# Retention's output gate: turned and multiplied in the chunks, or kept feature-major and multiplied behind the turn back

### Which function is being tuned?

```python
def _retention(q, k, v, s0):
    ...
    def step(s, inp):
        qb, kb, vb = inp
        scores = jnp.einsum('bhik,bhjk->bhij', qb, kb) * decay
        o = jnp.einsum('bhij,bhjv->bhiv', scores, vb) + jnp.einsum('bhik,bhkv->bhiv', qb * q_dec, s)
        s = s * c_dec + jnp.einsum('bhjk,bhjv->bhkv', kb * k_dec, vb)
        return s, o
...
        o, ret_last = _retention(q, k, v, st_ret[l])
        o = _rmsnorm(o, w['ret_norm_g'][l]).astype(x.dtype).reshape(bsz, L, D_RET)
        y_b = jax.nn.silu(r_g) * o
...
        mix = jnp.concatenate([y_a, y_b, y_c], axis=-1)
        x = x + jnp.einsum('blm,md->bld', mix, w['w_out'][l])
```

### What does the change do?

The gate stays feature-major, and is multiplied in after the turn back:

- **PE.** `a_ret` turns only the two value tiles, and `tail` only the two value tiles of the sample columns. The first turn of a unit no longer waits for the gate.
- **ACT.** `copy_vg` copies 256 columns. `gates_on` (a table load for Silu and one Silu over 128x2064) stands behind the squares of chunk 3, ahead of the table load for Sqrt, for both units. `y_hi` of the retention units is a copy of `xt`, in SBUF, with all 1032 columns, and waits for the gated result.
- **DVE.** In the chunks the multiplication by the gate becomes a copy out of PSUM. In the tail the new `turn_back_gated` makes gain times turned output times gate, from PSUM into `xt`, in two small and two large instructions; behind both large ones follow the two subtractions `xt − y_hi`, each with both inputs in SBUF. The copy and the multiplication for the sample tokens become one copy.
- **SP.** Unit 5's gate load is issued in chunk 0 of unit 5, when unit 4's second gated half is written, where it was issued behind the sample turns of unit 4.
- Some semaphores get new names, which changes nothing else.

```diff
@@ SP
-                if u > 3:
+                if u == 4:
                     sp.wait_ge(*sg.after("ys_turned", u - 1))
                     step()
                     load_slots(u, 4, Z0[u], "gate_loaded")
@@
                 for c in range(NCH):
                     ended(PLAN[u][f"a{c}"])
                     ended(PLAN[u][f"b{c}"])
+                    if (u, c) == (5, 0):
+                        sp.wait_ge(*sg.after("y_gated", (4, 1)))
+                        step()
+                        load_slots(5, 4, Z0[5], "gate_loaded")
@@ PE, first_out_pieces
-                if k == 0:
-                    pe.wait_ge(*sg.after("y_hi", (u, 2)))
                 pe.wait_ge(*sg.after("y_hi", (u, k)))
@@ PE, a_ret
-                pe.wait_ge(*sg.after("gate_act", u))
...
-            for n, t in enumerate((xt(u)[:, 0, s], xt(u)[:, 1, s], pt[:, Z0[u], s], pt[:, Z0[u] + 1, s])):
+            for n, t in enumerate((xt(u)[:, 0, s], xt(u)[:, 1, s])):
                 nc.tensor.transpose(ps[:, 7, 128 * n:128 * n + 128], t, ident)
@@ PE, tail
             turned = [xt(u)[:, 0, d], xt(u)[:, 1, d]]
-            if u >= 4:
-                turned += [pt[:, Z0[u], d], pt[:, Z0[u] + 1, d]]
@@ ACT, copy_vg
-            af(vg(c), ps[:, 7, :], ACT.Identity).then_inc(*sg.on("vg_ready", (u, c)))
+            af(vg(c)[:, 0:256], ps[:, 7, 0:256], ACT.Identity).then_inc(*sg.on("vg_ready", (u, c)))
@@ ACT, tail
+            if u >= 4:
+                for j in range(2):
+                    act.wait_ge(*sg.after("y_gated", (u, j)))
+                    af(yh[:, j, :], xt(u)[:, j, :], ACT.Identity).then_inc(*sg.on("y_hi", (u, j)))
+                    if u == 4 and j == 0:
+                        next_mask()
+                return
@@ ACT, the loop over units 4 and 5
-                gates_on(u)
                 copy_vg(u, 0)
                 for c in range(NCH):
                     if c + 1 < NCH:
                         copy_vg(u, c + 1)
                     square_r(u, c)
                     if c == 3:
+                        gates_on(u)
                         root_table(u)
                         widen_values(u)
@@ DVE, b_work_r
-            dve.wait_ge(*sg.after("vg_ready", (u, c)))
...
-            v.tensor_tensor(xt(u)[:, :, cols(c)], heads(ps[:, 6, 0:256], 2), heads(vg(c)[:, 256:512], 2),
-                            ALU.mult).then_inc(*sg.on("o_gated", (u, c)))
+            v.tensor_copy(xt(u)[:, :, cols(c)], heads(ps[:, 6, 0:256], 2)).then_inc(*sg.on("o_gated", (u, c)))
@@ DVE, tail
-            if u < 4:
-                v.tensor_copy(s_y, ps[0:8, 6, 0:256]).then_inc(*sg.on("sy_ready", u))
-            else:
-                v.tensor_copy(s_g, ps[0:8, 6, 256:512]).then_inc(*line.step())
-                dve.wait_ge(*line.last())
-                v.tensor_tensor(s_y, ps[0:8, 6, 0:256], s_g, ALU.mult).then_inc(*sg.on("sy_ready", u))
+            v.tensor_copy(s_y, ps[0:8, 6, 0:256]).then_inc(*sg.on("sy_ready", u))
...
+            if u >= 4:
+                turn_back_gated(u, g, r)
+                return
@@ DVE, new
+        def turn_back_gated(u, g, r):
+            yh, yl = Y(u)
+            gate = pt[:, Z0[u]:Z0[u] + 2, :]
+            dve.wait_ge(*sg.after("gate_act", u))
+            dve.wait_ge(*sg.after("p_ready", r))
+            for j in range(2):
+                ins = stt(xt(u)[:, j, d], ps[:, r % NB, 8 * j:8 * j + 8], g[:, j:j + 1], gate[:, j, d],
+                          ALU.mult, ALU.mult)
+            ins.then_inc(*sg.on(f"p_free{r % NB}", r))
+            for j in range(2):
+                dve.wait_ge(*sg.after("turned", (u, j)))
+                stt(xt(u)[:, j, 0:SEQ].rearrange("p (a n) -> p a n", a=2), ps[:, 4 + 2 * j:6 + 2 * j, :], g[:, j:j + 1],
+                    gate[:, j, 0:SEQ].rearrange("p (a n) -> p a n", a=2), ALU.mult,
+                    ALU.mult).then_inc(*sg.on("y_gated", (u, j)))
+            for j in range(2):
+                dve.wait_ge(*sg.after("y_hi", (u, j)))
+                ins = v.tensor_tensor(yl[:, j, :], xt(u)[:, j, :], yh[:, j, :].bitcast(F32), ALU.subtract)
```

More of the change, by code:

```diff
@@ L347, in build @@
     qs = small[:, 32:48].rearrange("p (b h) -> p b h", h=2)
-    s_y, s_g = ch[0:8, 2432:2688], ch[0:8, 2176:2432]
+    s_y = ch[0:8, 2432:2688]
     def g3(ap):
@@ L517, in spill @@
                 if i == 24:
-                    sp.wait_ge(*sg.after("t0_scaled"))
+                    sp.wait_ge(*sg.after("tile_scaled", 0))
                 elif i == 25:
-                    sp.wait_ge(*sg.after("t1_scaled"))
+                    sp.wait_ge(*sg.after("tile_scaled", 1))
                 else:
@@ L1185, in _ @@
                 ins = tile_k(4, 0, k, k == KD - 1)
-            ins.then_inc(*sg.on("t0_ready"))
+            ins.then_inc(*sg.on("tile_ready", 0))
             for k in range(5, KD):
@@ L1190, in _ @@
                     ins.then_inc(sg.sem("w_used0"), 1)
-            ins.then_inc(*sg.on("t1_ready"))
+            ins.then_inc(*sg.on("tile_ready", 1))
             pe.wait_ge(*sg.after("ident_loaded"))
@@ L1202, in _ @@
             ins.then_inc(*sg.on("dt_done"))
-            pe.wait_ge(*sg.after("t1_free"))
+            pe.wait_ge(*sg.after("tile_free", 1))
             run([("in", 26, 0)])
             pe.wait_ge(*sg.after("dt_taken"))
-            pe.wait_ge(*sg.after("t0_free"))
+            pe.wait_ge(*sg.after("tile_free", 0))
             spread_rstd("mix")
@@ L1536, in tail @@
             yh, _ = Y(u)
-            g = A("ssd_g", 2 * u - 4, 2) if u < 4 else A("ret_g", 2 * (u - 4), 2)
+            if u >= 4:
[5 more added lines that the diff above has]
+                return
+            g = A("ssd_g", 2 * u - 4, 2)
             r = RING["tail", u]
@@ L1546, in tail @@
                    scale=g[:, j:j + 1]).then_inc(*sg.on("y_hi", (u, j)))
-                if u == 4 and j == 0:
-                    next_mask()
         def next_mask():
@@ L1579, in _ @@
             act.wait_ge(*sg.after("sums_done"))
-            act.wait_ge(*sg.after("t0_ready"))
-            af(g3(ev[:, 0, :]), ps[:, 4:7, 0:TG], ACT.Identity).then_inc(*sg.on("t0_free"))
-            act.wait_ge(*sg.after("t1_ready"))
-            af(g3(ev[:, 1, :]), ps[:, 0:3, 0:TG], ACT.Identity).then_inc(*sg.on("t1_free"))
+            act.wait_ge(*sg.after("tile_ready", 0))
+            af(g3(ev[:, 0, :]), ps[:, 4:7, 0:TG], ACT.Identity).then_inc(*sg.on("tile_free", 0))
+            act.wait_ge(*sg.after("tile_ready", 1))
+            af(g3(ev[:, 1, :]), ps[:, 0:3, 0:TG], ACT.Identity).then_inc(*sg.on("tile_free", 1))
             root("mix")
@@ L1993, in rope_sum @@
                 dve.wait_ge(*sg.after("rope_done", u))
-            else:
-                ins.then_inc(*sg.on("rope_half", u))
         def rope(u, j):
@@ L2285, in _ @@
             take_rstd()
-            dve.wait_ge(*sg.after("t0_free"))
-            v.tensor_tensor(ev[:, 0, :], ev[:, 0, :], rstd[:], ALU.mult).then_inc(*sg.on("t0_scaled"))
-            dve.wait_ge(*sg.after("t1_free"))
-            v.tensor_tensor(ev[:, 1, :], ev[:, 1, :], rstd[:], ALU.mult).then_inc(*sg.on("t1_scaled"))
+            dve.wait_ge(*sg.after("tile_free", 0))
+            v.tensor_tensor(ev[:, 0, :], ev[:, 0, :], rstd[:], ALU.mult).then_inc(*sg.on("tile_scaled", 0))
+            dve.wait_ge(*sg.after("tile_free", 1))
+            v.tensor_tensor(ev[:, 1, :], ev[:, 1, :], rstd[:], ALU.mult).then_inc(*sg.on("tile_scaled", 1))
             run(in_tile(26))
```

2 lines of the change are left out of this document (1 added, 1 removed).

### What did one profiled run look like?

One profiled execution on the slowest core, in us unless ns is written; L12 is line 12 of the kernel. 1 busy time (PEld: TensorE's weight loads), 2 busy tenths in 40 slices (PEclk: granted clock), 3 DMA queues, 4 the chain that ended last, 5 costly groups with the idle time before them and its releaser, 6 DMA issues.

```text
span 2729.1 us, 51065 instructions
## 1 busy us (share of the span) xinstructions
PE 2685.6 (98%) x18801; PEld 2636.6 (97%) x18801; DVE 1985.2 (73%) x2490; ACT 865.7 (32%) x1380; POOL 1260.7 (46%) x732
## 2 busy tenths in 40 slices
PE   9999999999999999999999999999999999999997
PEld 9999999989999999999999999999999999999997
DVE  7658898478876666667946598875788666677778
ACT  4333231124322232223423342312343322233333
POOL 2333333212665666666533333232226666666663
PEclk9999999999999999999999999999999999999999
DMA  4324333321211111111223244244111111111112
GB/s 167 129 78 152 125 128 128 113 70 32 63 51 49 46 46 46 48 60 47 67 91 107 95 150 143 89 142 134 42 39 55 46 46 51 57 46 46 46 62 92
DMA packets 74103, 220.12 MB, mean 81 GB/s; under 512 B 18480, under 2 KB 19632, under 8 KB 72896
## 3 DMA queue, kind: packets, MB, share of 16 engines
q1 hardware_dynamic: 69584, 202.80, 22.8%
q10 hardware_dynamic: 4368, 15.33, 1.9%
HBM read 176.87 MB, written 41.73 MB: 80 GB/s over the span
## 4 chain that ended last, share of the span: by engine, by line
PE 57%; issue 18%; POOL 13%; DVE 7%; DMA 2%; ACT 1%; PEld 1%; POOLq 0%; DVEq 0%; SPq 0%; ACTq 0%
PE ps L909 17%; PE ps L911 16%; PE ps L910 16%; POOL sb_w_lo L812 9%; DMA sb_w_raw<-w 2%; DVE sb_pt L1947 1%; POOL sb_w_raw L855 1%; POOL sb_wsum L844 1%; DVE sb_x L1937 1%; POOL sb_w_raw L851 1%; PE ps L1043 1%; POOL sb_rawx L847 1%; PE ps L1157 1%; PE ps L1078 1%; PE ps L1079 1%
## 5 line engine op out<-in xcount | busy, mean ns | idle before, releaser
L812 POOL TENSOR_TENSOR sb_w_lo<-sb_w_raw,sb_w_hi 128x512 fp32r<-128x512 f32 (+1 forms) x348 | 640.4, 1845 | 426.1 <-ACT sb_w_hi L1735 418.5
L909 PE MATMUL ps<-sb_p_hi,sb_w_hi 128*128 128x258 f32 (+1 forms) x2528 | 729.7, 289 | 9.3 <-POOL sb_w_lo L812 8.6
L911 PE MATMUL ps<-sb_p_hi,sb_w_lo 128*128 128x258 f32 (+1 forms) x2528 | 726.5, 287 | 0.0
L910 PE MATMUL ps<-sb_p_lo,sb_w_hi 128*128 128x258 f32 (+1 forms) x2528 | 726.1, 287 | 0.0
L809 POOL TENSOR_TENSOR sb_w_hi<-sb_w_raw,sb_ones 128x1024 fp32r<-128x1024 f32 (+1 forms) x92 | 178.7, 1942 | 859.7 <-PEq L906 749.5
L909 PE MATMUL ps<-sb_h_hi,sb_w_hi 128*128 128x344 f32 x1632 | 535.8, 328 | 3.9 <-DVE sb_h_lo L1899 1.8
L910 PE MATMUL ps<-sb_h_lo,sb_w_hi 128*128 128x344 f32 x1632 | 524.0, 321 | 0.0
L911 PE MATMUL ps<-sb_h_hi,sb_w_lo 128*128 128x344 f32 x1632 | 522.4, 320 | 0.0
L909 PEld LDWEIGHTS ps<-sb_p_hi,sb_w_hi 128*128 128x128 f32 x2528 | 477.9, 189 | 11.8 <-POOL sb_w_lo L812 10.4
L910 PEld LDWEIGHTS ps<-sb_p_lo,sb_w_hi 128*128 128x128 f32 x2528 | 479.4, 190 | 0.0
L911 PEld LDWEIGHTS ps<-sb_p_hi,sb_w_lo 128*128 128x128 f32 x2528 | 478.2, 189 | 0.0
(11 more groups left out here) (336 smaller groups left out, 3695.6 us busy)
## 6 DMA issues: line engine op xcount, KB each, us to landing
sb_w_raw<-w SPq DMA_DIRECT2D x178, 512.0 KB, 3.8
proj<-sb_ev SPq DMA_DIRECT2D x56, 516.0 KB, 3.0
sb_rawx<-w SPq DMA_DIRECT2D x44, 512.0 KB, 3.5
sb_pt<-proj SPq DMA_DIRECT2D x20, 516.0 KB, 4.9
sb_raw<-proj SPq DMA_DIRECT2D x16, 516.0 KB, 4.5
sb_raw<-proj ACTq DMA_DIRECT2D x16, 516.0 KB, 4.3
sb_ch<-cumT SPq DMA_DIRECT2D x32, 256.0 KB, 3.9
...
```

The costliest lines, as they stand in the source:

```text
L812: return nc.gpsimd.tensor_tensor(o, a, h.bitcast(F32), ALU.subtract)
L909: mm(o, wh, ah, start=first, stop=False)
L910: mm(o, wh, al, start=False, stop=False)
L911: return mm(o, wl, ah, start=False, stop=last)
```

### How fast was the old version?

| | before |
|---|---|
| median of three runs | 2728.16 us |
| lowest and highest run | 2727.76 and 2735.53 us |
| span of the profiled execution | 2729.1 us |
| PE busy | 2685.6 us, 98% of the span |
| PE weight loads (PEld) busy | 2636.6 us, 97% |
| VectorE (DVE) busy | 1985.2 us, 73% |
| ScalarE (ACT) busy | 865.7 us, 32% |
| GpSimd (POOL) busy | 1260.7 us, 46% |

### What happened to the run time?

The kernel needs nearly the same time, 0.46% more.

Four runs of the changed kernel took 2740.37 to 2747.21 us, and four of the kernel before, beside them, 2727.76 to 2735.53. The comparison of the runs gives a ratio of **1.0046, interval 1.0035 to 1.0058**: about 0.5%, or 12.6 us, slower. That is over the 0.3% that I called the limit, inside the stated range, in the part of it that rival A held.

A forecast was written before the change was run, and what follows sets the result against it. PE, busy 2685.6 of 2729.1 us, was taken as the bound. Per layer −3.5 − 0.2 + 2.3 + 1.8 + 2.7 = +3.1, +6.3 for two, giving 2734.5 us; range 2729.5 to 2741.5.

The forecast's parts named there:

- rival A: PE's new waits make the clock fall, 1.7 to 2.5 us per stretch, giving 2737.9 to 2741.3 us; chance 0.35 (with D).
- at most one slow stretch: The main forecast's case: no more than one extra half-clock stretch behind the new waits, 2732 to 2736.3 us; chance 0.50.
- A's four stretches: Four extra half-clock stretches behind PE's new waits, giving 2741.3 us.
- Chunks: Eight chunks in two units each lose a pair of PE transposes, 0.22 us a pair: −3.5 us per layer.
- Behind chunk 3: In unit 5, PE waits for ACT's copy behind a second table load and the Silu: +2.3 us per layer.
- Turn back of unit 4: Gating first and POOL blocking DVE's subtraction delay the emptying of banks that PE waits for: +1.8 us per layer.
- Turn back of unit 5: PE waits directly for gating, copy and the subtraction blocked by POOL: +2.7 us per layer as the mean.
- unit 5's small turns: Small sample turns saved in unit 5's tail, 0.2 us, counted inside the term for its turn back.
- rival B: POOL doesn't block the subtraction, so the turn backs cost +1.3 and +1.0 us per layer: 2730.1 us; chance 0.10.
- The sum at full clock: All savings and waits added, without extra clock falls: +3.1 us per layer, +6.3 for two layers.
- Rival C: Every wait is hidden and the saving alone remains: 2720.8 us; chance 0.05.
- The clock: Granted clock behind PE's new waits: at most one extra slow stretch forecast, since most waits leave it at 1.00.

The follow-up runs named there:

- the two measurements: The changed kernel against the kernel before, measured twice in separate executions: ratio 1.0046 (four runs), then 1.0039 (five runs).
- no_gate: The kernel before with retention's gate left out of the result, its Silu still taken; ratio to before 0.9970.
- split_silu: The change with the gate's Silu taken in two halves, behind the squares of chunks 1 and 2; ratio to before 1.0018.
- combined: split_silu with unit 4's emptyings first, the gated product kept in PSUM, and line 974's matmuls of both halves ahead of line 980's; ratio to before 0.9993.
- filled_wait: The change with 19 transposes into unused PSUM columns ahead of PE's wait behind chunk 3 of unit 5; ratio to before 1.0036.

### Why was the prediction wrong in its likeliest case?

The forecast was 2734.5 us with 0.50 on "at most one slow stretch"; 0.46% over 2728.16 is 2740.7, inside the range, and what rival A gave (2737.9 to 2741.3) with a chance of 0.35. A's four stretches make +13.1; the two measurements gave +12.6 and +10.6, with the clock's part as A has it (6.9 against 6.8) and the sum at full clock lower than forecast. (A run's time is 2.1 us more than its span, 2740.37 and 2738.2, so the profiled execution of before stood some 3.0 over the median and not 0.9; the forecast, 2728.16 + 6.3, is the same.) By its steps:

- **Chunks, right.** 0.22 us per pair, 4.19 to 3.98 per chunk. no_gate puts the whole saving at 9.1 us at full clock; I had 7.4, and 7.8 with unit 5's small turns, which stood in another term.
- **Behind chunk 3, right.** Forecast 2.3 us per layer, read 2.13 and 2.09; split_silu puts both layers at 4.7. A table load took 1.28 us, as in the rows of before and not the 2.7 of the Trainium skill's rule of grouping by set (ScalarE: Activation LUTs, Table sets: the hidden batching unit). Its advice was not tested: split_silu makes as many switches as the change, at other places.
- **Turn back of unit 4, right in place and size.** PE stood 1.72 later behind it in both layers (from −0.84 to +0.88, and from +1.74 to +3.46, in the table of PE instructions); I had 1.8.
- **Turn back of unit 5, right.** Line 980 moved by 2.46 and 2.42 (from 1.66 and 7.46 at its start to 4.12 and 9.88), against 2.5 and 3.0; the waits before lines 974 and 980 were 1.66 and 1.02, against some 1.5 and 1.7. POOL is what blocks: rival B falls with the eight-column subtraction and with combined's, which ran beside POOL from PSUM, and the Trainium skill's rule (SBUF — State Buffer, Who interferes with whom) agrees with it.
- **The sum at full clock, a little high.** +6.3 forecast, +3.7 and +5.1 measured (the second for the change's first four runs, against 2714.1); the saving was 1.3 to 1.7 larger than I took it. Rival C falls with the waits that were read.
- **The clock, wrong.** The step that failed is the end of the sum, where the waits were counted by their length alone with at most one slow stretch, and the clock was left to a rival. It takes 6.9 us more in the change, nearly twice the net loss at full clock. The rows that I had read the earlier trace rows showed such a fall, 2.5 us in one window. From "most waits of this kernel leave the clock at 1.00" I drew that a fall is the exception; over the runs, six more idle times bring more falls on average, wherever in one execution they come, and filling those six took 4.4 of the 6.9 back.

What stays open is what decides, in one execution, at which of these places the clock falls: filling one of them (filled_wait) did not lower the total, filling the turn back or all three did. Open too is why PE waits longer for POOL in the kernels with fillers, 8.4 to 8.8 us where the change and its other variants have 5.7 to 7.1 (one profile of each).
